# Spreading the first unit's outputs, moving the level steps, scaling keys once, and opening with matmuls on ones

**Profiler page.** How to read it: one execution, slowest core, us unless ns; L and a number is a source line. 1 busy time by engine, 2 the same in 40 slices (tenths; PEclk the granted TensorE clock), 3 DMA queues, 4 the chain that set the end, 5 groups by cost and what they waited for, 6 DMA issues and landing times.

```text
span 1159.1 us, 15640 instructions; the slowest of 8 cores (1151.0 to 1159.1 us)
## 1 busy us (share of the span) xinstructions
PE 1018.9 (88%) x6234; PEld 786.9 (68%) x6234; DVE 903.1 (78%) x928; ACT 762.6 (66%) x732; POOL 121.1 (10%) x154
## 2 busy tenths in 40 slices
PE   5999999999999999999999989787776777586776
PEld 5887888888888988897888856454444444354453
DVE  5779487757698689689779899797777788777776
ACT  5796475666576666566477588677666676566664
POOL 1013101100031221212212100000000000000000
PEclk9999899999999999999999999999999999989988
DMA  9997688878799799799789799999999999999994
GB/s 261 317 314 256 196 289 300 272 268 274 269 298 335 253 287 346 252 285 326 252 267 304 263 332 343 335 341 344 338 341 342 340 336 345 340 330 342 344 327 152
DMA packets 52313, 349.26 MB, mean 301 GB/s; under 512 B 6146, under 2 KB 6547, under 8 KB 12048
## 3 DMA queue, kind: packets, MB, share of 16 engines
q1 hardware_dynamic: 49248, 338.24, 87.9%
q0 software_dynamic: 2992, 10.01, 2.5%
HBM read 341.61 MB, written 6.62 MB: 300 GB/s over the span
## 4 chain that ended last, share of the span: by engine, by line
PE 49%; DMA 24%; DVE 12%; ACT 6%; issue 5%; POOL 2%; SPq 1%; DVEq 0%; ACTq 0%
DMA raw<-weights 24%; PE acc L753 9%; PE acc L754 9%; DVE w_lo L1231 8%; PE acc L730 7%; PE acc L731 7%; PE acc L732 7%; ACT w_hi L971 5%; PE scored L705 3%; PE outs L705 3%; PE sums L705 2%; POOL tots L636 1%; POOL k L627 1%; PE folded L705 0%; SPq L549 0%
## 5 line engine op out<-in xcount | busy, mean ns | idle before, releaser
L1231 DVE TENSOR_TENSOR w_lo<-raw,w_hi 128x2048 fp32r<-128x2048 f32 x314 | 721.1, 2303 | 197.9 <-ACT w_hi L971 195.5
L971 ACT ACTIVATE w_hi<-raw 128x2048 fp32r<-128x2048 f32 x314 | 597.1, 1909 | 141.6 <-DMA raw<-weights 118.5
L730 PE MATMUL acc<-a_parts,w_hi 128*128 128x264 f32 x880 | 256.0, 291 | 4.4 <-DVE w_lo L1231 4.4
L731 PE MATMUL acc<-a_parts,w_hi 128*128 128x264 f32 x880 | 250.6, 285 | 0.0
L732 PE MATMUL acc<-a_parts,w_lo 128*128 128x264 f32 x880 | 250.3, 284 | 0.0
L753 PE MATMUL acc<-w_hi,own_h 128*80 128x512 f32 x416 | 170.3, 409 | 9.1 <-DVE w_lo L1231 6.5
L753 PE MATMUL acc<-w_hi,own_a 128*80 128x512 f32 x320 | 130.2, 407 | 50.4 <-DVE w_lo L1231 48.1
L730 PEld LDWEIGHTS acc<-a_parts,w_hi 128*128 128x128 f32 x880 | 167.0, 190 | 9.7 <-DVE w_lo L1231 7.8
L731 PEld LDWEIGHTS acc<-a_parts,w_hi 128*128 128x128 f32 x880 | 167.1, 190 | 1.5 <-issue 1.0
L732 PEld LDWEIGHTS acc<-a_parts,w_lo 128*128 128x128 f32 x880 | 166.2, 189 | 0.0
L754 PE MATMUL acc<-w_lo,own_h 128*80 128x512 f32 x416 | 164.2, 395 | 0.0
(11 more groups left out here) (231 smaller groups left out, 986.1 us busy)
## 6 DMA issues: line engine op xcount, KB each, us to landing
raw<-weights SPq DMA_DIRECT2D x314, 1024.0 KB, 11.6
raw<-weights SPq DMA_DIRECT2D x12, 256.0 KB, 12.6
work<-x_t SPq DMA_DIRECT2D x4, 528.0 KB, 9.5
raw<-weights SPq DMA_DIRECT2D x4, 512.0 KB, 12.2
st<-state_gla POOLq DMA_DIRECT2D x4, 512.0 KB, 11.0
gla_prompt<-ps POOLq DMA_DIRECT2D x8, 256.0 KB, 5.9
gla_sample<-st POOLq DMA_DIRECT2D x4, 512.0 KB, 9.8
st<-state_hgrn POOLq DMA_DIRECT2D x4, 256.0 KB, 7.3
```

The costliest lines, as they stand in the source:

```text
L730: pe.matmul(sums, hi[:, cols], a_hi[:, kt, :], start=kt == 0, stop=False)
L731: pe.matmul(sums, hi[:, cols], a_lo[:, kt, :], start=False, stop=False)
L971: act.activation(w_hi[:, i % PART_N, :], raw_of(i), ACT.Copy).then_inc(hi_made, 1)
L1231: dve.tensor_tensor(lo_of(i), raw_of(i), w_hi[:, i % PART_N, :].bitcast(F32), ALU.subtract).then_inc(lo_made, 1)
```

**Timings so far.**

| what | value |
|---|---|
| time, median of 3 runs | 1161.7 us (1160.78 to 1162.73) |
| the profiled execution's own time | 1160.88 us |
| its span, slowest core (5) | 1159.1 us |
| spans of the eight cores | 1151.0 to 1159.1 us |
| PE busy | 1018.9 us (88%) |
| DVE busy | 903.1 us (78%) |
| ACT busy | 762.6 us (66%) |
| chain that ended last | PE 49%, DMA 24%, DVE 12%, ACT 6% |
| data moved | 349.26 MB, mean 301 GB/s |

**Task.**

```python
h = rmsnorm(x, norm_mix)
q_a, k_a, v_a, gr_a, r_a, q_b, f_b, i_b, r_b, m_a, m_b = split(h @ w_in)
log_ga = log_sigmoid(gr_a @ w_gate2 + b_gate2) / 16
o_a, s_a = chunked(qa, ka, va, log_ga, s_gla)     # S_t = diag(exp(log_g_t)) S_{t-1} + k_t^T v_t,  o_t = q_t S_t
o_b, s_b = chunked(silu(q_b), 1 - f, i_b, log f, s_hg)
merged = sigmoid(m_a) * (norm(o_a) * silu(r_a) @ w_branch_a) + sigmoid(m_b) * (norm(o_b) * silu(r_b) @ w_branch_b)
x = x + merged @ w_out
x = x + square(relu(rmsnorm(x, norm_mlp) @ w_up)) @ w_down
```

**Patch.** Unit 0 is the first attention head. Its four output blocks are issued in four successive quarters, where they all stood after one. The level and score stages of batch 0 stand one quarter later, and the outputs of a unit wait for that unit's scores and no longer for all of its batch. Keys of the first batches are multiplied once by a stored square of the norm factor in place of twice by the factor; the square is written once, in space that is free at that time. The high and low parts of the input tokens are handed over tile by tile. PE runs 36 matmuls on a tile of ones, into a bank that is overwritten later, before its first product.

```diff
--- before.py
+++ after.py
@@ -75,6 +75,8 @@
 
 FIRST = 2
 
+WARM = 36
+
 
 
 
@@ -135,6 +137,10 @@
     return u // 2 if u < HA else GLA_B + u - HA
 
 
+def score_of(u):
+    return u % 2 if u < HA else heads_of(batch_of(u)) - 1
+
+
 def gate_tiles(half):
     return range(4 * half, 4 * half + 4)
 
@@ -223,22 +229,23 @@
 
                 first = self.levels_at(n)
                 for step in range(len(LEVEL_STEPS)):
-                    self.at(first + step + (1 if n == 0 else 0), "levels", n, step)
+                    self.at(first + step + (2 if n == 0 else 0), "levels", n, step)
                 for u in range(heads_of(n)):
-                    self.at(first + 5 + u, "scores", n, u)
+                    self.at(first + 5 + u + (1 if n == 0 else 0), "scores", n, u)
                 if n > 0:
                     at = self.at_quarter[LAST_TURN] if n == BATCHES - 1 else self.turned_at(n)
                     for j in range(4):
                         self.at(self.apart(at, sums_used), "turn_k", n, j)
                     k_turned = sums_used[-1]
             elif kind == "V":
-                scores = self.levels_at(batch_of(n)) + 5 + heads_of(batch_of(n))
+                b = batch_of(n)
+                scores = self.levels_at(b) + 6 + (1 if b == 0 else 0) + score_of(n)
                 for j in range(4):
                     self.at(quarters[j], "values", n, j)
                     turn = self.apart(max(quarters[j] + 4, turned), turns_used)
                     self.at(turn, "turn_v", n, j)
 
-                    done = max(turn + 1, scores, head_made if j == 3 else 0)
+                    done = max(turn + 1, scores + (j if n == 0 else 0), head_made if j == 3 else 0)
                     self.at(done, "out", n, j)
                 if n < HA:
                     self.at(done + 1, "adds", n)
@@ -351,7 +358,9 @@
         a_lo = a_parts[:, 1, :].rearrange("p (k t) -> p k t", t=T)
         hid = a_parts[:, :, :].rearrange("p a n -> p (a n)")[:, 0:FT * 2 * OWN].rearrange("p (k t) -> p k t", t=2 * OWN)
         own_a = sb("own_a", [P, KT, 2 * OWN], F32R)
+        own_b_at = nc.sbuf_base + -nc.sbuf_base % 32
         own_b = sb("own_b", [P, KT, 2 * OWN], F32R)
+        rstd_sq = nc.alloc_sbuf_tensor_at("rstd_sq", [P, T], F32, offset=own_b_at)
         own_h = sb("own_h", [P, KT, 2 * OWN], F32R)
         own_merged = own_h
         own_x2 = own_a
@@ -808,7 +817,7 @@
                 b = batch_of(u)
                 was_read(pe, "T", ("turn_v", u, v))
                 if v == 0:
-                    pe.wait_ge(scores_made, score_no(b, heads_of(b) - 1))
+                    pe.wait_ge(scores_made, score_no(b, score_of(u)))
                     pe.wait_ge(st_in[u % 2], 16 * (u // 2 + 1))
                     empty("U", ("out", u))
                 cols = slice(v * P, (v + 1) * P)
@@ -895,6 +904,9 @@
                     ins = pe.matmul(acc[0][:, 0:T], lo_of(0)[:, cols], a_hi[:, kt, :], start=False, stop=kt == KT - 1)
                 return ins
 
+            pe.wait_ge(zeroed, 1)
+            for n in range(WARM):
+                small(W[:, 0:P], ones[:], ones[:])
             pe.wait_ge(rank_ready, 1)
             for m in range(2):
                 for c in (2 * m, 2 * m + 1):
@@ -1120,8 +1132,8 @@
             def a_high(c):
                 act.wait_ge(x_in[c], 16)
                 for t in range(4 * c, 4 * c + 4):
-                    ins = act.activation(a_hi[:, t, :], x_sb[:, t, :], ACT.Copy, scale=vec[:, V_MIX + t:V_MIX + t + 1])
-                ins.then_inc(a_hi_made, 1)
+                    act.activation(a_hi[:, t, :], x_sb[:, t, :], ACT.Copy, scale=vec[:, V_MIX + t:V_MIX + t + 1])\
+                       .then_inc(a_hi_made, 1)
 
             def x_square(c):
                 act.activation(x_squares[c], x_sb[:, 4 * c:4 * c + 4, :], ACT.Square).then_inc(x_sq, 1)
@@ -1245,8 +1257,7 @@
                     dve.wait_ge(g_made, b + 1)
                     g = g_all[:, 4 * b + j, :]
                     evacuated(dve, "K", b, j)
-                    me.link(dve.tensor_tensor(k[:, j, :], k[:, j, :], rstd_neg[:], ALU.mult))
-                    dve.tensor_tensor(k[:, j, :], k[:, j, :], rstd_neg[:], ALU.mult)
+                    dve.tensor_tensor(k[:, j, :], k[:, j, :], rstd_sq[:], ALU.mult)
                 else:
 
                     was_filled(dve, "W", ("turn_k", b - 1, j))
@@ -1512,8 +1523,8 @@
             dve.tensor_tensor(soft[:, 1, :], second, most, ALU.subtract).then_inc(lb_max, 1)
 
             def a_low(c):
-                dve.wait_ge(a_hi_made, c + 1)
                 for t in range(4 * c, 4 * c + 4):
+                    dve.wait_ge(a_hi_made, t + 1)
                     ins = dve.scalar_tensor_tensor(out=a_lo[:, t, :], in0=x_sb[:, t, :],
                                                    scalar=vec[:, V_MIX + t:V_MIX + t + 1],
                                                    in1=a_hi[:, t, :].bitcast(F32), op0=ALU.mult, op1=ALU.subtract)
@@ -1551,6 +1562,7 @@
                 dve.tensor_tensor(gr, acc[2][0:2 * RANK, 0:T], norm_t[0:2 * RANK, :], ALU.mult)\
                    .then_inc(acc_free[2], 1)
                 dve.tensor_scalar(rstd_neg[:], norm_t, -1.0, 1.0, ALU.mult, ALU.mult)
+                dve.tensor_tensor(rstd_sq[:], norm_t, norm_t, ALU.mult)
                 dve.tensor_copy(guess_t[0:1, 0:OWN], norm_t[0:1, PRE:T])
                 dve.tensor_copy(guess_t[0:1, OWN:2 * OWN], norm_t[0:1, PRE:T]).then_inc(own_row_made, 1)
 
```

**Outcome.** Run time stayed within half a per cent, down by 0.26%.

The changed kernel takes 1159.28 us in the median of 19 runs, against 1162.36 us for the kernel before, measured again beside it (19 runs). The ratio is 0.9974, with a 95% interval of 0.9968 to 0.9981: some 3 us, or 0.26%, faster. A few executions of each kernel (here one of 19, at 1231.9 us) run longer at a lower granted clock on some cores; medians in this text include them, ratios and mean spans do not.

The account below looks back on a forecast made before the run. PE was taken to set the pace in the first 130 us, the DMA engines only after some 700 us. Gains of 3.4 + 2 = 5.4 us, less a little for unit 0's later stages, gave 1156.8 us, between 1152 and 1161.5.

Parts of the forecast that it names:

- Both terms of the sum: In the first 130 us: 3.4 us from the granted clock and 2 us from waits for DVE, 5.4 us together.
- the clock: After unit 0's output burst, 117 to 122 us: spreading the blocks removes the drop, which cost PE 3.4 us.
- PE's waits: Four waits for DVE's low parts, long ones between 78 and 104 us: 2 us of 3.4 us counted as gain.
- the later level steps: Between 78 and 104 us: level steps put behind one more split, counted within the 2 us.
- The opening matmuls: Before PE's first product: no gain, as the third quarter waits for weights; no cost, as PE would be idle.
- the hand-over of the tokens by tiles: At the start: meets the same limit, the third quarter's weights that landed at 26.7 us; no gain counted.
- The one added multiply: On DVE, earlier than the four saved ones: comes where PE doesn't wait; no cost counted.
- the early gain reaches the end: DMA engines take over only after some 700 us, so what PE gains early should reach the end.
- transfers stopped while the clock was low: Near 117 to 122 us and after: the transfers stop while the granted clock falls to 0.50 and 0.58.
- The way to the other side: Unit 0's later stages crowd unit 1's tiles; bank waits and a burst elsewhere: 1165 us; chance of slower 0.07.

**Why the prediction was right, and where its terms were off.**

Measured: 3.1 us between the medians (1162.36 and 1159.28 us), where I had forecast 4.9 (1156.8 us, range 1152 to 1161.5). The direction was right, and so were the two main mechanisms. Both terms of the sum, 3.4 us for the clock and 2 us for PE's waits, were too large. One part of the second, the later level steps, brought nothing, and on one core of the changed kernel's trace PE lost 3.8 us early on, which I had not foreseen.

**The main cause: PE's clock seldom falls any more after unit 0's outputs, and DVE has four multiplies less where PE waited for it.** The weights come in quarters, tiles of 1 MB, and the change acts around quarters 13 to 25. Between the first products of these two, PE needs 55.3 us before and 51.7 us after in the mean of eight cores. Of these 3.6 us, 1.9 are the clock and 1.7 the waits. At quarter 25 the changed kernel is 3.1 us ahead, as one core had lost 3.8 us before quarter 13 (0.5 in the mean), and 3.1 us is also what the time shows; its interval reaches from 2.2 to 3.7 us.

**The clock, forecast 3.4 us, measured 1.9.** The claim was that the burst of four output blocks of unit 0, the first head, brings the granted clock to 0.50, and that spreading them over four quarters removes the fall. Both hold. With the burst put back into the changed kernel the clock fell on all eight cores and PE needed 55.3 us again; with the spreading alone on the kernel before it fell on none, and PE needed 53.2 us. What was off is the size: I took it from the slowest core, which had one of the four longest falls. Three cores had a fall half as long and one had none, and the four groups stand cleanly apart: 53.1 us without a fall, 54.7 with 3.4 us at half clock, 56.3 with 6.8 us. So 6.8 us cost 3.1 us and 3.4 us cost 1.6. The mean over the cores before was 2.15 us, and 0.2 of it is left after, on one core. The Trainium skill, "TensorE: Matmul & The Clock Gate", section "Terms", puts the penalty at the time spent below full clock times one minus the ratio. By that rule, as an estimate, 6.8 us cost 3.4 and 3.4 us cost 1.7; the traces come close and a little under. Part 1 of that page, "The HAM clock gate", says under "What's actually happening" that K is binary, half or full. The falls near 120 us agree: the mean clocks of 0.87, 0.50 and 0.58 that I read in three stretches of one core came from a single fall of 6.8 us, all of it at 0.50. Two cores of the second chip do not: the measured clock stood at 0.81 there for many stretches, up to 36 us long.

**DVE, forecast 2 us, measured 1.7.** The claim was that four saved multiplies of keys and the later level steps (the stages of decay that DVE makes ahead of the scores) shorten PE's waits for low parts, the remainders of the weights. Cores that kept their clock went from 53.1 to 51.45 us. With the keys multiplied twice again they needed 53.0 us: the four multiplies, each 0.4 us and one link, are 1.6 of the 1.7. The later level steps bring nothing. With them put back PE needed 51.5 us: its wait of 1.2 us for a low part near 99 us came back, and a wait of 1.1 us for the score copies, which the later levels had made, went. Four more multiplies are saved on the next batch, after 150 us, and brought nothing: from quarter 25 to quarter 160 both kernels take 531.7 us.

**A cost that I had not named.** The later levels also move the scores one quarter on. In the three kernels with later levels and spread outputs (the whole change twice, without the opening matmuls, with keys multiplied twice) the clock still fell near 115 us on 11 of 32 traced cores; in the two with spread outputs and the levels where they were, on none of 16. Before it was 7 of 8. Nearness to the first output block alone doesn't explain it: the scores of unit 1 stand in one quarter with that block in the whole change, and they also do with the levels where they were. What differs between these two is the place of unit 0's scores: behind a quarter that is multiplied with the core's own 40 tokens in the first, behind one with all 264 tokens in the second. Whether this brings the falls, no run shows. These falls cost the whole change 0.2 us in the mean in one trace and 0.6 in another.

**The opening matmuls, forecast nothing, and nothing gained.** The claim was that PE's third quarter waits for its weights, whatever the speed of the first two, and that the hand-over of the tokens by tiles meets the same limit. Its first product came at 29.9 us before, 29.8 after, and 29.8 with the change but no opening matmuls, though the first products ran 0.12 us apart in place of 0.22. The times of the last two, 1159.1 us with and 1158.3 us without them, lie within each other's scatter. That they cost nothing either is not shown. Before quarter 13, at about 77 us, the clock fell to 0.50 on 7 of 40 traced cores in the five traces with opening matmuls, and on none of 24 in the three traces without. On the one chip where the two were run side by side it was none of 8 in either, so the cause stays open.

**The one added multiply, forecast free.** The claim was that the multiply that makes the stored square comes where PE doesn't wait. It stands just ahead of the two copies that make a row which PE's next stage needs. On 6 of the 40 cores with opening matmuls, PE waited 0.3 to 0.8 us for that row near 44 us; on none of the 24 without them. The multiply takes 0.41 us. No run leaves it out alone.

**That the early gain reaches the end.** The claim was that transfers wait for PE until about 700 us, and that the gain then passes through. The first pair of traces seemed to deny it, with nearly equal mean spans (1154.8 and 1155.4 us). That was the chance of one execution each, and the traced one of the kernel before, at 1160.9 us, was 1.5 us quicker than its median. With the change on another chip the mean span over all executions compared was 3.0 us under that of the kernel before (1153.5 against 1156.5 us), close to the 3.1 us that PE had gained by quarter 25. That transfers stopped while the clock was low, as I had read it, was no sign of the clock, though: on the core of before that kept its clock the DMA share was 0.00 in the same stretch.

**The way to the other side**, a burst elsewhere and waits for banks, was forecast at 1165 us in all; it came only as the few short falls above. No wait for a bank of unit 0's state shows in PE's waits.

**What to carry to other kernels.**

Read a clock fall on all cores before you price it: the slowest core of one trace may have the longest fall. Narrow products that stand in a block between dense ones can be worth spreading, one block for each stretch of dense work: here that took the fall away on all of 16 cores. The falls that were left came in the kernels whose scores stood one quarter later. To judge a change of a few microseconds in a long stream, time the same product on every core in both traces; spans alone scatter more than the change.

**What the hardware showed that I had not expected.**

PE can be busy without a gap and still lose its clock: in the kernel before, the slowest core was busy for all of 117 to 128 us, and its clock was at 0.50 for 6.8 us of them. Falls near 120 us lasted 3.4 or 6.8 us, and 10.2 us on some cores with the burst put back into the changed kernel. In one execution of the kernel before, one of the eight cores had none, three had 3.4 us and four had 6.8 us. The core of before that kept its clock, from 117 to 128 us (columns: stretch, length, busy time of PE, PEld, DVE, ACT and POOL, granted clock, DMA share, GB/s):

```profile
117.00:122.00 5.00, 5.00 (x45) 5.00 (x45) 0.12 (x1) 2.31 (x3) 1.26 (x5) 1.00 0.45 185
122.00:125.00 3.00, 3.00 (x28) 3.00 (x27) 2.53 (x2) 0.00 (x0) 0.00 (x0) 1.00 0.00 0
125.00:128.00 3.00, 3.00 (x21) 2.25 (x20) 0.00 (x0) 2.53 (x4) 0.00 (x0) 1.00 0.51 137
```

In the changed kernel core 5 had a fall of 6.8 us at 45.7 us, far from any output block, and from quarter 2 to quarter 13 it took 3.8 us longer than the mean of the others. PE had waited for DVE just ahead of it, for the row that stands behind the added multiply:

```profile
44.19 0.30 PE L714 MATMUL folded<-ones,kver 1*80 1x1 f32 x2 [0.83 <-DVE kver L1567]
```

Five more cores of the five traces with opening matmuls waited there, for 0.3 to 0.6 us. On one of them the clock fell too (at 46.5 us, for 3.4 us), on four it didn't, so what brought the fall is open.

On the second chip, cores 6 and 7 show a third value of the granted clock, 0.81, in the same stretches on both. It stood so for the whole of the 17 us below, with PE busy without a gap, and is no mean over a fall. Core 6, with the burst put back into the changed kernel:

```profile
64.00:81.00 17.00, 17.00 (x99) 14.02 (x98) 12.14 (x14) 16.94 (x16) 0.58 (x1) 0.81 1.00 310
```

Up to quarter 160 these stretches add up to 172 to 184 us in the four traces of that chip. From quarter 25 to quarter 160 these two cores took 543 to 545 us, where the others took 531 to 533.
